# Delta stage: who forms the scan's inputs, who clips the decay differences, and when

**Profiler page.** The page is one execution under the profiler, slowest core; times in us unless marked ns, Lnnn a source line. Parts: engine busy times, 40 slices in busy tenths (PEclk is TensorE's granted clock), DMA queues, the critical chain, the costliest instruction groups (busy, mean ns, idle before and its releaser), DMA issues. The chain is left out here.

```text
span 4332.2 us, 54605 instructions
## 1 busy us (share of the span) xinstructions
PE 3899.2 (90%) x20807; PEld 3275.0 (76%) x20807; DVE 2022.4 (47%) x3433; ACT 1901.9 (44%) x3305; POOL 1090.6 (25%) x596
## 2 busy tenths in 40 slices
PE   8989998879959999996788875897999999999998
PEld 6879996757737777875677864897888778888886
DVE  4358774277745222322667667674234232000353
ACT  5248766257746555331454444564224242111232
POOL 0034430010012333220333343213532011212341
PEclk9999998789979999998889897998999999999999
DMA  3743214489954232222221212114643023212342
GB/s 124 257 129 104 54 40 146 169 339 420 421 222 145 91 105 84 90 88 79 55 77 43 77 55 79 55 35 155 220 142 119 31 96 114 83 62 82 129 146 102
DMA packets 337173, 548.38 MB, mean 127 GB/s; under 512 B 117091, under 2 KB 210147, under 8 KB 325859
## 3 DMA queue, kind: packets, MB, share of 16 engines
q1 hardware_dynamic: 318988, 478.76, 33.0%
q10 hardware_dynamic: 10720, 39.85, 2.3%
q0 software_dynamic: 7200, 26.22, 1.6%
HBM read 400.63 MB, written 144.11 MB: 126 GB/s over the span
## 5 line engine op out<-in xcount | busy, mean ns | idle before, releaser
L3391 POOL TENSOR_TENSOR end_w_lo<-end_w_raw,end_w_hi 128x1024 fp32r<-128x1024 f32 x144 | 353.5, 2464 | 837.7 <-ACT end_w_hi L3580 837.6
L3823 PE MATMUL end_ps<-end_xT_hi,end_w_hi 128*128 128x512 f32 (+1 forms) x896 | 345.3, 385 | 4.2 <-DVE end_xT_lo L3420 2.4
L3823 PE MATMUL end_ps<-end_xT_lo,end_w_hi 128*128 128x512 f32 (+1 forms) x896 | 343.3, 383 | 0.0
L3823 PE MATMUL end_ps<-end_xT_hi,end_w_lo 128*128 128x512 f32 (+1 forms) x896 | 343.2, 383 | 0.0
L3580 ACT ACTIVATE end_w_hi<-end_w_raw 128x1024 fp32r<-128x1024 f32 x144 | 150.2, 1056 | 269.3 <-PE end_ps L3823 139.0
L2736 POOL TENSOR_TENSOR mid_w_lo<-mid_w_raw,mid_w_hi 128x1024 fp32r<-128x1024 f32 (+1 forms) x64 | 153.0, 2395 | 406.6 <-ACT mid_w_hi L2924 406.6
L3094 PE MATMUL mid_ps<-mid_w_hi,mid_xT_hi 128*128 128x512 f32 x576 | 229.3, 398 | 1.8 <-DVE mid_xT_lo L2798 1.8
L3552 DVE TENSOR_TENSOR end_rows<-end_rows,end_ps 128x512 f32<-128x512 f32 x44 | 30.3, 688 | 417.5 <-PE end_ps L3823 417.5
L3094 PE MATMUL mid_ps<-mid_w_lo,mid_xT_hi 128*128 128x512 f32 x576 | 224.9, 391 | 0.0
L3094 PE MATMUL mid_ps<-mid_w_hi,mid_xT_lo 128*128 128x512 f32 x576 | 224.9, 390 | 0.0
L3823 PE MATMUL end_ps<-end_w_hi,end_xT_hi 128*128 128x512 f32 x544 | 214.4, 394 | 0.0
(11 more groups left out here) (585 smaller groups left out, 10472.3 us busy)
## 6 DMA issues: line engine op xcount, KB each, us to landing
moe_wgu<-in_w_gate_up SPq DMA_DIRECT2D x34, 2048.0 KB, 11.7
moe_wd<-in_w_down SPq DMA_DIRECT2D x34, 1024.0 KB, 14.1
mid_w_raw<-in_w_in SPq DMA_DIRECT2D x60, 512.0 KB, 3.9
end_w_raw<-in_w_ffn_in SPq DMA_DIRECT2D x88, 256.0 KB, 3.1
end_w_raw<-in_w_ffn_out SPq DMA_DIRECT2D x44, 512.0 KB, 3.6
expert_rows<-moe_out ACTq DMA_DIRECT2D x34, 512.0 KB, 11.4
in_tail<-mid_y SPq DMA_DIRECT2D x56, 256.0 KB, 2.1
qkvT<-mid_conv SPq DMA_DIRECT2D x24, 512.0 KB, 4.5
```

The costliest lines, as they stand in the source:

```text
L3391: pool.tensor_tensor(halves(w_lo, piece), w_raw[:, 2 * q:2 * q + 2], halves(w_hi, piece).bitcast(F32), ALU.subtract).then_inc(w_split, 1)
L3823: ins = pe.matmul(o_, lhsT, rhs, start=(k == 0 and part == 0), stop=(k == KC - 1 and part == 2))
```

**Old kernel.**

- median of 3 runs: 4330.96 us (4327.16 to 4335.42)
- profiled execution: its own time, its span: 4334.06 us, 4332.2 us
- busy share of the span: TensorE (PE) 90%, VectorE (DVE) 47%, ScalarE (ACT) 44%, GpSimd (POOL) 25%
- one window of the delta stage, 2328.40 to 2398.00 us: 69.60 us: PE 59.38 busy, DVE 47.43, ACT 33.99, POOL 24.23; granted clock 0.84

**Task.**

```python
diff = g[..., :, None] - g[..., None, :]
decay = jnp.where(tri, jnp.exp(jnp.where(tri, diff, 0.0)), 0.0)
L = jnp.where(strict, jnp.einsum("bhncd,bhnsd->bhncs", k_beta, k) * decay, 0.0)
t_inv = lax.linalg.triangular_solve(eye + L, ...)
u = jnp.einsum("bhncs,bhnsd->bhncd", t_inv, v_beta)
w = jnp.einsum("bhncs,bhnsd->bhncd", t_inv, k_beta * jnp.exp(g)[..., None])
qk = jnp.where(tri, jnp.einsum("bhncd,bhnsd->bhncs", q, k) * decay, 0.0)
q_g = q * jnp.exp(g)[..., None]
k_d = k * jnp.exp(g_last[..., None] - g)[..., None]

def step(S, xs):
    qg_c, kd_c, u_c, w_c, qk_c, dl_c = xs
    v_new = u_c - jnp.einsum("bhcd,bhde->bhce", w_c, S)
    o = jnp.einsum("bhcd,bhde->bhce", qg_c, S) + jnp.einsum("bhcs,bhse->bhce", qk_c, v_new)
    S = S * dl_c[..., None, None] + jnp.einsum("bhcd,bhce->bhde", kd_c, v_new)
    return S, o
```

**Modification.** GpSimd no longer forms the differences; the tile diff and its semaphore go (its space becomes row_tables, for the last window). VectorE reads the broadcast row and the unit's own column straight, one unit at a time, and subtracts and clips in one instruction and subtracts and masks in another: 8 instructions of 128 columns for four units in place of 2 of 512. This spread moves from batches 28 to 31 to batches 32 to 35, each behind the copy of its batch, and the exponentials move behind the copies of the u and w products. GpSimd forms kd and qg one unit at a time, each when the scan step of head w-1 that read the old one is done, and clears the next inverse after that, not before. The turning and keeping of k and the exponential of the decay rows move up by one or two batches.

```diff
-        out.append(FAR * (j < i))
+        out.append(-FAR * (j < i))
...
-        GRAM_AT, TURN_AT, KEEP_AT = (1, 3, 5, 7), (10, 12, 24, 25), (11, 13, 25, 26)
+        GRAM_AT, TURN_AT, KEEP_AT = (1, 3, 5, 7), (10, 12, 22, 24), (11, 13, 23, 25)
         FIRST_AT = (1, 3, 5, 7)
-        DECAY_AT, SQUARE_AT, SPREAD_AT, EXP_AT = (2, 4, 6, 8), (10, 12, 14, 16), (28, 29, 30, 31), (32, 33, 34, 35)
+        DECAY_AT, SQUARE_AT, SPREAD_AT = (2, 4, 6, 8), (10, 12, 14, 16), (32, 33, 34, 35)
...
-                def relate(h, b):
...
-                    pool.tensor_tensor(diff[:, b], rows, cols, ALU.subtract).then_inc(rel_done, 1)
...
-                def scan_inputs(h):
-                    if h:
-                        pool.wait_ge(sd_done, NI * h)
+                def scan_inputs(h, c):
+                    if c == 0:
+                        pool.wait_ge(tok_done, 4 * (h + 1))
+                        pool.wait_ge(eg_done, h + 1)
                     for d in range(2):
-                        ins = pool.tensor_tensor(kd[:, d * NT:(d + 1) * NT], ktok[:], by(h, E_REST, d), ALU.mult)
-                    ins.then_inc(kd_done, 1)
-                    pool.wait_ge(eg_done, h + 1)
-                    for d in range(2):
-                        ins = pool.tensor_tensor(qg[:, d * NT:(d + 1) * NT], qk[:, h % 2, :, 1], EGB[:, d].rearrange("p (t c) -> p t c", c=P), ALU.mult)
-                    ins.then_inc(qg_done, 1)
+                        t = chunk_at(c, d)
+                        k = d * NT + t
+                        if h:
+                            pool.wait_ge(sd_done, NI * (h - 1) + 2 * c + d + 1)
+                        pool.tensor_tensor(kd[:, k], ktok[:, t], vec[:, h % 3, E_REST, d, t:t + 1].to_broadcast([P, P]), ALU.mult).then_inc(kd_done, 1)
+                        pool.tensor_tensor(qg[:, k], qk[:, h % 2, t, 1], EGB[:, d, t * P:(t + 1) * P], ALU.mult).then_inc(qg_done, 1)
...
-                for b in range(NB):
-                    relate(0, b)
                 clear(0)
-                for b in range(NB):
-                    relate(1, b)
                 for w in range(H):
                     values(w)
                     if w:
                         weigh_z(w - 1)
+                    for c in range(NT):
+                        scan_inputs(w, c)
+                        if w + 1 == H:
+                            if c in (0, 1, 5):
+                                square_rows((0, 1, 5).index(c))
+                            if c in (3, 7):
+                                cross_products(c // 4)
                     if w + 1 < H:
                         clear(w + 1)
-                    else:
-                        square_rows(0)
-                        square_rows(1)
-                        cross_products(0)
-                        square_rows(2)
-                        cross_products(1)
-                    scan_inputs(w)
-                    if w + 2 < H:
-                        for b in range(NB):
-                            relate(w + 2, b)
...
                 def spread(h, b):
-                    dve.wait_ge(rel_done, NB * h + b + 1)
-                    d = b // (NB // 2)
-                    dve.tensor_scalar(E[:, b, 0], diff[:, b], 0.0, None, ALU.max)
-                    dve.scalar_tensor_tensor(out=E[:, b, 1], in0=diff[:, b], scalar=0.0, op0=ALU.min, op1=ALU.subtract,
-                                             in1=masks[:, d].unsqueeze(1).to_broadcast([P, 4, P])).then_inc(spread_done, 1)
+                    if b == 0:
+                        dve.wait_ge(gb_in, 32 * (h + 1))
+                        dve.wait_ge(vec_in[h % 3], 16 * (h // 3 + 1))
+                    d, t0 = b // 2, b % 2 * 4
+                    for n in range(4):
+                        row, own = GB[:, d, (t0 + n) * P:(t0 + n + 1) * P], vec[:, h % 3, G_, d, t0 + n:t0 + n + 1]
+                        dve.tensor_scalar(E[:, b, 0, n], row, own, 0.0, ALU.subtract, ALU.max)
+                        ins = dve.scalar_tensor_tensor(out=E[:, b, 1, n], in0=row, scalar=own, op0=ALU.subtract, op1=ALU.min, in1=masks[:, d])
+                    ins.then_inc(spread_done, 1)
...
-                            if i == 23:
+                            if i == 21:
                                 decay_rows(w + 1)
                             if i in KEEP_AT:
                                 keep_tok(w + 1, KEEP_AT.index(i))
-                            if w + 2 < H and i in EXP_AT:
-                                exponents(w + 2, EXP_AT.index(i))
...
                             act.activation(block4(dst, b), bank(uw_bank(2 * b + m)), ACT.Copy).then_inc(uw_copied, 1)
+                        if w + 2 < H:
+                            exponents(w + 2, b)
...
-                        if c == 0:
-                            pe.wait_ge(kd_done, h + 1)
-                            pe.wait_ge(qg_done, h + 1)
+                        pe.wait_ge(kd_done, n)
+                        pe.wait_ge(qg_done, n)
```

More of the change, by code:

```diff
@@ L1297, in delta @@
         E = st.sb("E", [P, NB, 2, 4, P])
-        diff = st.sb("diff", [P, NB, 4, P])
+        row_tables = st.sb("row_tables", [P, 2, 4, P])
         L, inv = (st.sb(n, [P, 2, NI, P]) for n in ("L", "inv"))
@@ L1323, in delta @@
         row_w = L_blocks[:, RH:RH + 2]
-        row_cs, row_sn = (diff[:, m].rearrange("p n c -> p (n c)").rearrange("p (t g n) -> p t g n", g=2, n=N4) for m in range(2))
+        row_cs, row_sn = (row_tables[:, m].rearrange("p n c -> p (n c)").rearrange("p (t g n) -> p t g n", g=2, n=N4) for m in range(2))
         row_sq = g_blocks(GB)[:, 0:RH]
@@ L1345, in delta @@
         eps_set, turned, tok_done, grams, grams_kept = (st.sem(s) for s in ("eps_set", "turned", "tok_done", "grams", "grams_kept"))
-        rel_done, spread_done, exp_done, L_set, zero_set, eg_done = (
-            st.sem(s) for s in ("rel_done", "spread_done", "exp_done", "L_set", "zero_set", "eg_done"))
+        spread_done, exp_done, L_set, zero_set, eg_done = (
+            st.sem(s) for s in ("spread_done", "exp_done", "L_set", "zero_set", "eg_done"))
         lower_out, inv_in = st.sems_of("lower_out", 2), st.sems_of("inv_in", 2)
@@ L1397, in load_qk @@
                     if h >= 2:
-                        sp.wait_ge(qg_done, h - 1)
+                        sp.wait_ge(qg_done, NI * (h - 1))
                     for j, m in ((1, 0), (0, 1)):
@@ L1407, in load_rows @@
                         sp.wait_ge(S_done, NI * (h - 2))
-                        sp.wait_ge(kd_done, h - 2)
+                        sp.wait_ge(kd_done, NI * (h - 2))
                     sp.dma_start(vec[:, h % 3], vectors[h]).then_inc(vec_in[h % 3], 16)
@@ L1411, in load_rows @@
                         sp.wait_ge(eg_done, h)
-                        sp.wait_ge(rel_done, NB * h)
+                        sp.wait_ge(spread_done, NB * h)
                     for d in range(2):
@@ L1458, in load_rows_in @@
                     if t == 0:
-                        sp.wait_ge(qg_done, H - 1)
+                        sp.wait_ge(qg_done, NI * (H - 1))
                     if t == 1:
@@ L1462, in load_rows_in @@
                     if t == 5:
-                        sp.wait_ge(qg_done, H)
-                        sp.wait_ge(kd_done, H)
+                        sp.wait_ge(qg_done, NI * H)
+                        sp.wait_ge(kd_done, NI * H)
                     sp.dma_start(row_x[t], rows_in[t]).then_inc(row_in[t], 16)
@@ L1508, in _ @@
                 pool.memset(eps[:], EPS).then_inc(eps_set, 1)
-                def relate(h, b):
-                    if b == 0:
-                        pool.wait_ge(gb_in, 32 * (h + 1))
-                        pool.wait_ge(vec_in[h % 3], 16 * (h // 3 + 1))
-                    if h:
[L1515 to L1518, removed]
-                    pool.tensor_tensor(diff[:, b], rows, cols, ALU.subtract).then_inc(rel_done, 1)
                 def clear(h):
@@ L1782, in keep_tok @@
                     if h and i == 2:
-                        act.wait_ge(kd_done, h)
+                        act.wait_ge(kd_done, NI * h)
                     act.wait_ge(turned, 4 * h + i + 1)
@@ L1789, in decay_rows @@
                     if h:
-                        act.wait_ge(qg_done, h)
+                        act.wait_ge(qg_done, NI * h)
                     act.activation(EGB[:], GB[:], ACT.Exp).then_inc(eg_done, 1)
```

**Outcome.** The edit saved 1.2% of the run time.

| | median us | ratio to before, 95% interval |
|---|---|---|
| before | 4333.19 (4327.16 to 4336.48, 4 runs) | |
| changed | 4282.44 (4276.11 to 4287.12, 4 runs) | 0.9883 (0.9866 to 0.9901) |

The kernel is 50.8 us faster, 1.2%. The profiled execution has a span of 4285.3 us against 4332.2.

What follows compares the result with a forecast made beforehand. TensorE was taken to set the pace of a delta-stage window except in two gaps ending on VectorE, held up by GpSimd. About 7 us net in windows 1 to 6 (42 us), plus perhaps 3 at the start, gave 4286 us, range 4268 to 4308.

Steps and rivals of the forecast that it cites:

- this hold and this gap: Delta stage: GpSimd's qg products hold VectorE's elimination products to 2.28 us, delaying level-two copies; TensorE's 4.34 us gap goes.
- both gaps: Delta stage, TensorE: gaps of 4.34 and 2.92 us, both ending on VectorE held up by GpSimd, go.
- 2 us a window for turning k earlier: Level-three copies: about 2 us more gained because k is turned and kept earlier.
- Added costs: Late u products wait some 2 us for three spreads of 2 us each; ScalarE's exponentials cost at most as much beside that.
- 7 us in each of windows 1 to 6: Delta stage: net gain of about 7 us in each of windows 1 to 6, or 42 us.
- The start: First window: less held elimination at its start, a gain of perhaps 3 us.
- The last window: Last window: row work waits on scan steps in one place and comes earlier in another; nothing counted.

**Why the prediction was right, and where its sum was not.**

**The main cause.** In every window from 1 to 6 GpSimd used to form kd and qg in four instructions of 1.9 to 2.3 us right behind the scan, just as VectorE began the tiny products of the elimination. Each of the first four products was held until a GpSimd instruction ended and took up to 2.28 us instead of 0.20; the copies of level two stood behind them, TensorE idled 4.34 us, and its granted clock fell. With the same work cut into units of 0.40 and 0.46 us that run during the scan, the products take 0.2 us and the gap is gone. With the four long instructions put back alone, the kernel took 4320.79 us instead of 4282.44 and the gap came back at 4.02 us; with the cutting into units alone in the old kernel it took 4308.29 against 4334.77. The forecast named this hold and this gap, and was right in both.

**Two halves, not one.** The forecast let both gaps go, 4.34 us ahead of the level-three turns and 2.92 us ahead of the u products, and did not say which part of the change frees which. The units free the first. The second shrinks only with the other half, differences off GpSimd and the spread behind the copies: in five windows the waits for the level-three copies grew from 21.2 to 27.0 us with the units alone, and fell to 10.0 with the other half alone. Over the kernel before, the units alone give 26.5 us, the rest without them 14.0 us, the whole 50.8: each half alone leaves a gap at which the clock still falls (granted clock in windows 1 to 5: 0.89 to 0.92 with the units alone, 0.89 to 0.97 with the rest alone, 0.97 to 1.00 with the whole change).

**The step that was wrong: 2 us a window for turning k earlier.** With turning, keeping and the decay rows' exponential put back, the kernel took 4280.56 us, no slower. TensorE's whole wait for the kept k (ScalarE's copy of the turned k) in the kernel before was 1.3 us a window, less than the 2 us that were to be gained on it, and it grew to 1.8.

**The term that was missing: the clock.** The forecast counted the idle time of the gaps and nothing for the lower clock behind them. In windows 1 to 5 TensorE's busy time fell from 290.3 to 264.8 us for the same 2321 instructions, 5.1 us a window, with the granted clock at 0.99 instead of 0.87. That is more than half of the 46.4 us gained there.

**Added costs: too small by some 2.6 us a window.** About 2 us were forecast for the u products, for three spreads ahead of the last copy; a spread measured 1.84 us (2297.42 to 2299.26) where 2 were estimated. That part was sound: the copies behind spreads still cost 12.2 us in five windows, 2.4 a window. Not forecast were waits for transfers that TensorE now catches up with: for the rows of q and k at the start of the scan (from 0.8 to 5.3 us in the five windows) and for the next head's solved blocks (from none to 3.9), 1.7 us a window, and the 0.5 us more for the kept k.

**The sum came close partly by luck.** Forecast: 7 us in each of windows 1 to 6 (two gaps, 4.34 and 2.92, and 2 for k, less 2) and 3 at the start, 4286 us. Measured: 9.3 us in each of windows 1 to 5, 4.3 in window 6, 3.9 at the start, 2.8 lost in the last window, 4282.44 us. In windows 1 to 5 the terms were 4.4 for the first gap, 4.2 for the second (the 2.92 was that of one window), 5.1 for the clock, none for k, less 4.6 of costs, together 9.1. A missing gain (the clock) and a second gap taken too short were offset for the greater part by a gain that did not come (k) and by costs taken too low. In window 6 there is no spread and so no second gap; the forecast counted it like the others.

**The start: right size, wrong reason.** The first elimination was expected to be held less, for perhaps 3 us. It ended 38.1 us after the first gram product, against 37.8 before: it began later and was held by every unit. The 3.9 us come later in that first window, where the wait for the level-three copies fell from 4.8 to 2.2 us and the first u products took 1.16 us instead of 2.04, at the upper clock.

**The last window: nothing was counted, 2.8 us were lost, and the cause stays open.** There VectorE waits 7.1 us, 5.6 of it at once, for the rotated rows' cross products, which now stand behind scan inputs on GpSimd (1.5 us for the same tile before), and TensorE gets a wait of 5.5 us for an output of the scan. But with the units alone, where the last window kept its old order and that wait its 1.5 us, the last window took 120.8 us too (118.1 before, 120.9 in the changed kernel). So the new order of the row work is not shown to be the cause.

**What to carry to other kernels.**

A long GpSimd instruction that reads SBUF was here a wait for the VectorE operations that read SBUF alone at that moment: where the VectorE work is a chain of tiny operations, cut GpSimd's work into units and lay it beside VectorE operations that read PSUM. When a gap of TensorE closes, add what the lower clock behind it had cost; here that was more than half of the gain (25.5 of 46.4 us in five windows). And look for the second gap behind the first: alone, each half of this change was worth about a half or a quarter of the whole.

**What the runs showed of the hardware.**

- The hold goes by instruction, and it is short when GpSimd's instructions are short. At the start of the changed kernel GpSimd's units run without a pause beside the first elimination, as VectorE's timeline shows:

```profile
2068.31 0.32 DVE L1634 TENSOR_TENSOR delta_small<-delta_small 128x56 f32<-128x56 f32 x1
2068.66 0.38 DVE L1632 TENSOR_TENSOR delta_small<-delta_small 128x54 f32<-128x54 f32 x1
2069.08 0.32 DVE L1634 TENSOR_TENSOR delta_small<-delta_small 128x54 f32<-128x54 f32 x1
```

  and GpSimd's:

```profile
2068.14 0.41 POOL L1536 TENSOR_TENSOR delta_kd<-delta_tok,delta_vec 128x128 f32<-128x128 f32 x1
2068.50 0.47 POOL L1537 TENSOR_TENSOR delta_qg<-delta_qk,delta_EGB 128x128 f32<-128x128 f32 x1
2068.91 0.41 POOL L1536 TENSOR_TENSOR delta_kd<-delta_tok,delta_vec 128x128 f32<-128x128 f32 x1
```

  One product passes per GpSimd instruction, at 0.32 and 0.38 us in turn instead of 0.20 to 0.22. Operations with one SBUF input were held too: in the kernel before, a copy of 64x256 took 1.17 us beside a difference, and 0.38 in the changed kernel. Beside the clearing, which writes only, products took 0.18 to 0.20 us, and operations that read one input from PSUM were not held: an update of the state took 0.35 us beside a GpSimd product of 1.90.
- The Trainium skill, page "SBUF — State Buffer", section "SBUF: two separate sides", says that the port pair of VectorE and GpSimd is an exclusive lock held for the whole instruction, which VectorE operations with two SBUF inputs need only against a GpSimd operation that reads SBUF. The traces here agree: 2.28 us beside a GpSimd product of 2.33, 0.18 to 0.20 beside the clearing.
- Cutting is not free for GpSimd: a kd unit of 128 columns took 0.40 us, where an eighth of the 1.9 us block is 0.24. With the units alone, GpSimd's busy time in a window rose from 24.2 to 29.3 us; in the changed kernel it stayed at 24.2, since the 4.0 us of differences went. TensorE waited for no unit in either.
